# Sixteen instead of thirty-two whole fp32 weight pieces in the last projections of a hybrid decoder trunk

## What was changed

Only pieces with `j == 1` and odd `kq` stay whole: 8 in `O` and 8 in `T`; the other 16 are split. Two more split buffers are opened in columns of `u_hi`/`u_lo` for the last stretch, eight in all; the split embedding rows move out of the way. The lead is counted in pieces to be split, whole pieces left out: 5 for `M`, `V` and `O`, 7 for the first row group of `O`, 4 for `E` and `T`; a bound keeps the splits within the raw buffers. The transposed activations of even row groups are split in all four rows instead of two.

```diff
+WR_LAST = 2
...
-def schedule():
+def schedule(whole):
...
-        lead = LEAD + (WR_MORE if entry[0] in "MVOET" else 0)
-        while split[-1] < len(pieces) + lead:
+        lead = LEAD + (WR_MORE if entry[0] in "MVO" else 0) + (WR_LAST if entry[0] == "O" and entry[1] == 0 else 0) + (entry[0] in "ET")
+        while sum(w not in whole for w in range(len(pieces) + 1, split[-1] + 2)) <= lead and split[-1] < len(pieces) + RAW + RAW_MORE - 1:
             split.append(split[-1] + 1)
             order.append(("split", split[-1]))
...
-ORDER, PIECES, RAWS = schedule()
+WHOLE = {q for q, e in enumerate(schedule(set())[1]) if e[0] in "OT" and e[3] == 1 and e[1] % 2}
+ORDER, PIECES, RAWS = schedule(WHOLE)
...
-WHOLE = {q for q, e in enumerate(PIECES) if e[0] in "OT" and e[3] == 1}
+def halves(q):
+
+    return 2 if q % 2 else 4
...
-W_WIDE = PIECE_NO["M", 0] + LEAD
-W_NEXT = list(range(WR, WR + WR_MORE)) + [(W_WIDE + q) % WR for q in range(WR)]
-W_SLOT = {w: w % WR if n < W_WIDE else W_NEXT[(n - W_WIDE) % (WR + WR_MORE)]
-          for n, w in enumerate(w for w in range(len(PIECES)) if w not in WHOLE)}
+def w_slots():
+
+    out, ring = {}, list(range(WR))
+    for w in (w for w in range(len(PIECES)) if w not in WHOLE):
+        if w == PIECE_NO["M", 0] + LEAD:
+            ring = list(range(WR, WR + WR_MORE)) + ring
+        if w in LAST_FROM:
+            ring = list(range(WR + WR_MORE, WR + WR_MORE + WR_LAST)) + ring
+        out[w] = ring.pop(0)
+        ring.append(out[w])
+    return out
+
+LAST_FROM = [e[1] for e in ORDER[ORDER.index(("V", KT // 2 - 1, 1, PIECE_NO["V", KT // 2 - 1, 1])):]
+             if e[0] == "split" and e[1] not in WHOLE][:1]
+W_SLOT = w_slots()
...
             if W_OLD[w] is not None:
                 eng.wait_ge(piece_done, W_OLD[w] + 1)
+            elif W_SLOT[w] >= WR + WR_MORE:
+                product_done(eng, ("V", KT // 2 - 1, 1))
...
-                    nc.scalar.copy(u_hi[:, 4 * q:4 * q + 2, Y_COLS], y_tmp[q % 2][:, 0:2 * P].rearrange("p (a n) -> p a n", n=P)).then_inc(yt_hi, 1)
+                    n = halves(q)
+                    nc.scalar.copy(u_hi[:, 4 * q:4 * q + n, Y_COLS], y_tmp[q % 2][:, 0:n * P].rearrange("p (a n) -> p a n", n=P)).then_inc(yt_hi, 1)
```

More of the change, by code:

```diff
@@ L359, in build @@
         y_tmp = [unit(17), unit(18)]
-        y_whole, h_whole = [unit(36), unit(39)], [unit(26), unit(27)]
+        y_whole, h_whole = unit(36), unit(26)
         h_tok = unit(19, 4)
@@ L388, in build @@
         Y_COLS, H_COLS, P_COLS = slice(0, P), slice(P, 2 * P), slice(2 * P, 3 * P)
+        P_ROW = 6
         const_loaded, rows_loaded, x_again = sem("const_loaded"), sem("rows_loaded"), sem("x_again")
@@ L487, in w_at @@
                 return w_hi[:, slot, c0:c1], w_lo[:, slot, c0:c1]
-            k0 = (slot - WR) * PIECE // P
+            k0 = (slot - WR) % 2 * PIECE // P
             k = k0 + c0 // P if c1 - c0 == P else slice(k0 + c0 // P, k0 + c1 // P)
-            return u_hi[:, k, OWN_COLS], u_lo[:, k, OWN_COLS]
+            cols = OWN_COLS if slot < WR + WR_MORE else P_COLS
+            return u_hi[:, k, cols], u_lo[:, k, cols]
         def raw_for(w):
@@ L517, in whole_row @@
         def whole_row(k):
-            return k // 4 * 2 + k % 2
+            return k // 8 * 2 + k % 2
         def whole_pair(rows_of, q):
-            return rows_of[q // 2][:, q % 2 * 2 * P:q % 2 * 2 * P + 2 * P].rearrange("p (a n) -> p a n", n=P)
+            return rows_of[:, q // 2 * 2 * P:q // 2 * 2 * P + 2 * P].rearrange("p (a n) -> p a n", n=P)
         def product_done(eng, entry):
@@ L630, in whole @@
                 r, kk = whole_row(k), k % 2
-                return mm(ps, rows_of[r // 4][:, r % 4 * P:r % 4 * P + P], raw_at(RAW_NO["w", w])[:, kk * G:(kk + 1) * G],
+                return mm(ps, rows_of[:, r * P:r * P + P], raw_at(RAW_NO["w", w])[:, kk * G:(kk + 1) * G],
                           start=False, stop=stop)
@@ L840, in _ @@
                         pe.wait_ge(yt_f, b - 1)
-                        pe.wait_ge(yt_whole, b - 1)
+                        if b % 2:
+                            pe.wait_ge(yt_whole, b // 2)
                     for q in range(4):
@@ L854, in _ @@
                         pe.wait_ge(yt_lo, kq + 1)
-                        pe.wait_ge(yt_whole, kq + 1)
+                        if kq % 2:
+                            pe.wait_ge(yt_whole, kq // 2 + 1)
                     wait_piece(w)
@@ L869, in _ @@
                         pe.wait_ge(ht_f, g - 1)
-                        pe.wait_ge(ht_whole, g - 1)
+                        if g % 2:
+                            pe.wait_ge(ht_whole, g // 2)
                     for q in range(4):
@@ L884, in _ @@
                     for k in range(2):
-                        last = passes(own_ps[g % 2][:, :], u_hi[:, k, P_COLS], u_lo[:, k, P_COLS], *weights(w, k * G, k * G + G),
+                        last = passes(own_ps[g % 2][:, :], u_hi[:, P_ROW + k, H_COLS], u_lo[:, P_ROW + k, H_COLS], *weights(w, k * G, k * G + G),
                                       k == 0, k == 1)
@@ L894, in _ @@
                         pe.wait_ge(ht_lo, kq + 1)
-                        pe.wait_ge(ht_whole, kq + 1)
+                        if kq % 2:
+                            pe.wait_ge(ht_whole, kq // 2 + 1)
                     wait_piece(w)
@@ L1071, in _ @@
                     act.wait_ge(p_loaded, 16)
-                    nc.scalar.copy(u_hi[:, 0:2, P_COLS], p_t.rearrange("p (a n) -> p a n", n=P)).then_inc(p_hi, 1)
+                    nc.scalar.copy(u_hi[:, P_ROW:P_ROW + 2, H_COLS], p_t.rearrange("p (a n) -> p a n", n=P)).then_inc(p_hi, 1)
                 elif kind == "ytrH":
@@ L1088, in _ @@
                     act.wait_ge(ht_f, g + 1)
-                    nc.scalar.copy(u_hi[:, 4 * g:4 * g + 2, H_COLS], t_tmp[g % 2][:, 0:2 * P].rearrange("p (a n) -> p a n", n=P)).then_inc(ht_hi, 1)
+                    n = halves(g)
+                    nc.scalar.copy(u_hi[:, 4 * g:4 * g + n, H_COLS], t_tmp[g % 2][:, 0:n * P].rearrange("p (a n) -> p a n", n=P)).then_inc(ht_hi, 1)
                 elif kind == "hrms":
@@ L1148, in newton, with row_scale @@
                 return v.tensor_tensor(r, y0, tmp, ALU.mult)
-            def row_scale(w, k):
-                return bass.AP(w.tensor, w.offset + k, [w.ap[0], [1, 2], [0, P]])
+            def row_scale(w, k, n):
+                return bass.AP(w.tensor, w.offset + k, [w.ap[0], [1, n], [0, P]])
             def mean_square(ss):
@@ L1438, in _ @@
                     vec_e.wait_ge(p_hi, 1)
-                    v.tensor_tensor(u_lo[:, 0:2, P_COLS], p_t.rearrange("p (a n) -> p a n", n=P),
-                                    u_hi[:, 0:2, P_COLS].bitcast(F32), ALU.subtract).then_inc(p_lo, 1)
+                    v.tensor_tensor(u_lo[:, P_ROW:P_ROW + 2, H_COLS], p_t.rearrange("p (a n) -> p a n", n=P),
+                                    u_hi[:, P_ROW:P_ROW + 2, H_COLS].bitcast(F32), ALU.subtract).then_inc(p_lo, 1)
                 elif kind == "ytrF":
@@ L1445, in _ @@
                         vec_e.wait_ge(yt_lo, q - 1)
-                    y3 = y_tmp[q % 2][:, 0:2 * P].rearrange("p (a n) -> p a n", n=P)
+                    n = halves(q)
+                    y3 = y_tmp[q % 2][:, 0:n * P].rearrange("p (a n) -> p a n", n=P)
                     t3 = tr[q % 2][:, :].rearrange("p (a n) -> p a n", n=P)
-                    v.tensor_tensor(y3, t3[:, 0:2, :], row_scale(hn, 4 * q), ALU.mult).then_inc(yt_f, 1)
-                    v.tensor_tensor(whole_pair(y_whole, q), t3[:, 2:4, :], row_scale(hn, 4 * q + 2),
-                                    ALU.mult).then_inc(yt_whole, 1)
+                    v.tensor_tensor(y3, t3[:, 0:n, :], row_scale(hn, 4 * q, n), ALU.mult).then_inc(yt_f, 1)
+                    if n == 2:
+                        v.tensor_tensor(whole_pair(y_whole, q), t3[:, 2:4, :], row_scale(hn, 4 * q + 2, 2),
+                                        ALU.mult).then_inc(yt_whole, 1)
                 elif kind == "ytrL":
                     q = e[1]
-                    y3 = y_tmp[q % 2][:, 0:2 * P].rearrange("p (a n) -> p a n", n=P)
+                    n = halves(q)
+                    y3 = y_tmp[q % 2][:, 0:n * P].rearrange("p (a n) -> p a n", n=P)
                     vec_e.wait_ge(yt_hi, q + 1)
-                    v.tensor_tensor(u_lo[:, 4 * q:4 * q + 2, Y_COLS], y3, u_hi[:, 4 * q:4 * q + 2, Y_COLS].bitcast(F32),
+                    v.tensor_tensor(u_lo[:, 4 * q:4 * q + n, Y_COLS], y3, u_hi[:, 4 * q:4 * q + n, Y_COLS].bitcast(F32),
                                     ALU.subtract).then_inc(yt_lo, 1)
@@ L1467, in _ @@
                         vec_e.wait_ge(ht_lo, g - 1)
-                    h3 = t_tmp[g % 2][:, 0:2 * P].rearrange("p (a n) -> p a n", n=P)
+                    n = halves(g)
+                    h3 = t_tmp[g % 2][:, 0:n * P].rearrange("p (a n) -> p a n", n=P)
                     t3 = tr[g % 2][:, :].rearrange("p (a n) -> p a n", n=P)
```

(12 more changed lines are left out.)

## What the kernel has to compute

```python
u = rms_norm(h, norm_mix_w[i])
proj = u @ w_in[i]                                   # 2048 x 7184
...                                                  # two gated linear attentions, 8 + 4 heads
y = jnp.concatenate([y_h, y_g], axis=-1) @ w_out[i]  # 2048 x 2048
h = h + y
e = rms_norm(p[i] @ ple_proj[i], ple_norm_w[i])      # 256 x 2048
gate = jax.nn.sigmoid(rms_norm(h, ple_gate_norm_w[i]) @ ple_gate_w[i] + ple_gate_b[i])
h = h + gate * e
return rms_norm(h, final_norm_w)
```

## Where the time went without the edit

| | |
|---|---|
| time before, median of 3 runs | 853.91 us (851.41 to 854.13) |
| profiled execution, its time | 852.34 us |
| profiled execution, span of the slowest core | 850.6 us (8 cores: 845.1 to 850.6) |
| PE busy | 825.9 us (97%) |
| PEld busy | 668.3 us (79%) |
| DVE busy | 505.0 us (59%) |
| ACT busy | 397.6 us (47%) |
| HBM read | 141.36 MB |
| granted TensorE clock, mean of each core | 0.990 to 0.994 |

### Its profile

How to read it: one execution, slowest core, us unless ns; L and a number is a source line. 1 busy time by engine, 2 the same in 40 slices (tenths; PEclk the granted TensorE clock), 3 DMA queues, 4 the chain that set the end, 5 groups by cost and what they waited for, 6 DMA issues and landing times.

```text
span 850.6 us, 10135 instructions; the slowest of 8 cores (845.1 to 850.6 us)
## 1 busy us (share of the span) xinstructions
PE 825.9 (97%) x3874; PEld 668.3 (79%) x3874; DVE 505.0 (59%) x714; ACT 397.6 (47%) x572; POOL 45.4 (5%) x53
## 2 busy tenths in 40 slices
PE   7999999999999999999999999999999999999993
PEld 7787888888888888887788888888798888766651
DVE  3966655354447456765665755667767435557565
ACT  5744545242346424444545444647534343446544
POOL 0000000000000000000010110000333010000000
PEclk9999999999999999999999999999999999999997
DMA  8743242323239133553453454455652576499981
GB/s 247 249 156 120 79 172 99 124 75 99 73 101 264 58 100 122 175 195 127 146 195 129 149 176 146 149 198 198 226 170 99 173 229 224 154 316 334 328 300 50
DMA packets 39200, 143.08 MB, mean 168 GB/s; under 512 B 4528, under 2 KB 4528, under 8 KB 38768
## 3 DMA queue, kind: packets, MB, share of 16 engines
q1 hardware_dynamic: 37008, 133.22, 47.9%
q0 software_dynamic: 2144, 9.21, 3.0%
HBM read 141.36 MB, written 1.05 MB: 167 GB/s over the span
## 4 chain that ended last, share of the span: by engine, by line
PE 83%; DVE 7%; ACT 4%; DMA 3%; issue 2%; SPq 0%; ACTq 0%; DVEq 0%
PE acc L614 15%; PE acc L616 15%; PE acc L615 15%; PE own L614 8%; PE own L616 8%; PE own L615 8%; PE acc L631 2%; DVE w_lo L1177 2%; PE misc L631 2%; PE st L631 2%; DMA arena<-in_x_feat 2%; PE tr L722 1%; PE tr L823 1%; PE st L732 1%; ACT w_hi L934 1%
## 5 line engine op out<-in xcount | busy, mean ns | idle before, releaser
L1177 DVE TENSOR_TENSOR w_lo<-raw,w_hi 128x1024 fp32r<-128x1024 f32 x128 | 157.5, 1240 | 117.5 <-ACT w_hi L934 116.7
L614 PE MATMUL acc<-u_hi,w_lo 128*128 128x512 f32 x536 | 211.4, 394 | 6.0 <-DVE u_lo L1184 3.9
L616 PE MATMUL acc<-u_hi,w_hi 128*128 128x512 f32 x536 | 208.9, 390 | 0.0
L615 PE MATMUL acc<-u_lo,w_hi 128*128 128x512 f32 x536 | 208.7, 389 | 0.0
L934 ACT CAST w_hi<-raw 128x1024 fp32r<-128x1024 f32 x128 | 133.3, 1047 | 82.1 <-PE acc L616 37.4
L614 PEld LDWEIGHTS acc<-u_hi,w_lo 128*128 128x128 f32 x536 | 100.6, 188 | 30.1 <-issue 6.8
L616 PEld LDWEIGHTS acc<-u_hi,w_hi 128*128 128x128 f32 x536 | 100.6, 188 | 21.3
L615 PEld LDWEIGHTS acc<-u_lo,w_hi 128*128 128x128 f32 x536 | 100.7, 188 | 20.9 <-issue 0.7
L1177 DVE TENSOR_TENSOR w_lo<-arena,w_hi 128x1024 fp32r<-128x1024 f32 x54 | 66.7, 1240 | 32.0 <-ACT w_hi L934 31.7
L614 PE MATMUL own<-u_hi,w_lo 128*128 128x512 f32 x192 | 75.8, 395 | 0.0
L616 PE MATMUL own<-u_hi,w_hi 128*128 128x512 f32 x192 | 74.8, 390 | 0.0
(11 more groups left out here) (269 smaller groups left out, 1153.6 us busy)
## 6 DMA issues: line engine op xcount, KB each, us to landing
raw<-in_slabs SPq DMA_DIRECT2D x148, 512.0 KB, 4.7
arena<-in_slabs SPq DMA_DIRECT2D x72, 512.0 KB, 5.9
raw<-in_x_feat SPq DMA_DIRECT2D x12, 512.0 KB, 5.9
arena<-in_x_tok POOLq DMA_DIRECT2D x8, 512.0 KB, 5.8
arena<-in_x_moment SPq DMA_DIRECT2D x8, 512.0 KB, 4.5
raw<-in_x_moment SPq DMA_DIRECT2D x8, 512.0 KB, 4.0
arena<-in_x_feat SPq DMA_DIRECT2D x4, 512.0 KB, 9.7
arena<-in_rows POOLq DMA_DIRECT2D x2, 1024.0 KB, 12.1
```

What stands on the lines that cost most here:

```text
L614: mm(ps, s_lo, m_hi, start=start, stop=False)
L615: mm(ps, s_hi, m_lo, start=False, stop=False)
L616: return mm(ps, s_hi, m_hi, start=False, stop=stop)
L1177: v.tensor_tensor(lo, raw_for(w), hi.bitcast(F32), ALU.subtract).then_inc(lo_done, 1)
```

## A guess before measuring

TensorE's own work was taken to bound the last projections, barely ahead of the weight transfers. Of 5.1 us saved, about 0.7 us would be lost to late splits: 853.9 - 4.4 = 849.5 us, range 847.3 to 853.5.

## Timing with the edit

Slower: a run takes 1.2% more time than it did.

| | before | after |
|---|---|---|
| time, median of 5 runs each | 851.95 us (850.56 to 854.13) | 864.14 us (859.96 to 885.66) |
| ratio to before | | 1.0115, 95% interval 1.0092 to 1.0139 |
| profiled execution, its time | 852.34 us | 859.96 us |
| span of the slowest core (of all cores) | 850.6 us (845.1 to 850.6) | 857.9 us (853.8 to 857.9) |
| PE busy | 825.9 us | 824.3 us |

The kernel became slower by 1.15%, some 9.8 us of 851.95. The two slowest cores are different ones (core 1 before, core 3 after), so core 3 is taken in both where two moments are compared.

What follows compares the result with a forecast made beforehand.

Steps and rivals of the forecast that it cites:

- The saved work: Last projections, TensorE: sixteen pieces split instead of whole, 16 x 0.32 = 5.1 us less, all on the path.
- The added splits "off the path on average": Last projections: 16 splits add some 20 us on a VectorE 58% to 68% busy, claimed off the path on average.
- The way to a slower kernel: Last two column groups: splits queue behind closing steps and late landings, TensorE dry about 4 us each, near 857 us; slower 0.11.
- the sum allowed 0.7: Near the end of the last projections: about 0.7 us of the saving lost to late splits.
- The head start of the transfers: From 720 to 740 us: two more split buffers and earlier-freed raw buffers let transfers run some four pieces, about 6 us, further ahead.

## Review

### Why the prediction was wrong

Forecast was 849.5 us, faster; measured is a ratio of 1.0115, slower by 9.8 us.

**The main cause.** The change lets splits of weight pieces run further ahead in the one order that ScalarE and VectorE follow. That puts splits of far pieces, some with transfers that had not landed, ahead of two short VectorE steps on which TensorE's next transposition depends: the scaling of y and the residual sums. TensorE waited 3.2 us for the first and 4.8 us for the second, 11.2 us with three late splits near the end, on a core that had no such wait before; its last projections grew by 11.4 us. With the lead of the kernel before put back, and the 16 whole pieces and eight buffers kept, the ratio fell from 1.0115 to 0.9969 (0.9956 to 0.9983).

**The saved work: right in kind, a little too large.** Sixteen pieces split instead of whole were to save 5.1 us on TensorE. With the lead of the kernel before put back, TensorE was busy in the last projections for 102.8 to 103.6 us on the eight cores, against 107.55 before on a core without waits, both at a clock of 1.00: 3.9 to 4.7 us less. On the slowest core 2.7 us of waits remained, and the kernel came out 2.6 us faster. In the changed kernel itself two spells of low clock took back about as much as was saved.

**The added splits "off the path on average": the step that failed.** The prediction said that both engines work in order and that closing steps lie among the splits, and then still judged by the average, a VectorE busy 58% to 68%. The average was harmless: with the lead of the kernel before put back, VectorE did the same work in the last projections (84.2 us, against 84.6 in the changed kernel) in 105.7 us instead of 119.0, 80% busy instead of 71%, and the kernel was faster. What counts is which split stands in front of which step. The diff says it: the lead counts only pieces to be split, so the y scaling now stands behind the splits up to piece 12 instead of 8, and the first residual sum behind those up to 26 instead of 24. With only the steps moved ahead of those splits, lead and number of splits unchanged, the kernel took 867.31 us on a chip with a lower clock, on which before took 874.92. With the long lead alone, all 32 pieces whole and no split added, it took 878.99 us on that chip, with 5.4 us of waits for the residual sums.

**The way to a slower kernel: right in kind, wrong in place and chance.** It was named as splits queueing behind closing steps in the last two column groups, with a time near 857 us, and slower was given 0.11. There TensorE lost only 2.6 us on the slowest core, in two waits for splits (with a third, earlier one, 3.2 us of late splits where the sum allowed 0.7). The larger part came earlier and the other way round: short steps queued behind splits.

**The head start of the transfers: wrong.** About 6 us were expected from buffers freed earlier and two more split buffers. With nine raw buffers, piece 18 takes the buffer of piece 9, a whole piece, which comes free only when its product is done. So in both kernels the transfers run at most nine pieces ahead at each whole piece, and what they gain before the first one is lost there: the issuing queue waited 9.6 us at one stroke for a product, and on the same core the DMA share rose from 0.51 to 0.67 in 720 to 740 us and fell from 0.98 to 0.68 in 740 to 760 us. With the lead of the kernel before put back it was still only 0.72 there on the slowest core (0.82 to 0.89 on the others), and that kernel was faster, so the lost head start alone does not make the kernel slow. The loss can also feed itself: when TensorE waits, whole pieces hold their buffers, transfers go out later, and the next split is later. That share is small: with the first wait down from 3.2 to 0.4 us, by the y scaling moved ahead, the waits for the residual sums fell only from 4.8 to 4.1 us.

**Not in the sum at all: the clock.** Behind two of the waits TensorE ran at its lower clock level for a few us, 1.7 us lost each time on the slowest core. It is not the main cause: in a second set of executions two cores of the changed kernel kept a clock of 1.00 there, and their last projections still took 115.4 us, against 105.9 and 105.7 on the same cores with the lead of the kernel before.

**What stays open.** Moving only the y scaling ahead gave 1.0061 (1.0042 to 1.0080), so about half of the loss against the kernel before hangs on that one step, and 0.54 of the 1.46 points between the two leads. How the rest divides between the residual sums and the late splits at the end is open: both steps moved ahead ran only on the chip with the lower clock, without the changed kernel beside them.

### What to carry to other kernels

A prefetch lead on an engine that works in order is also a delay for every short step listed behind the prefetched work: before lengthening it, list for each step that another engine waits for which prefetched items now stand in front of it, and when their data land. Spare busy time on that engine says nothing about this. And a ring of buffers is only as far ahead as its slowest release: one buffer in four that is held until the product is done set the lead of the whole ring here (read from the order and the issuing queue's waits; no run varied it).

### What the hardware showed

A wait of 3.2 us was followed by a granted clock of 0.55 in the next 3 us, at a whole piece of 3.14 us instead of 1.73; one of 2.7 us was followed by a low clock too (0.91 over the 20 us around it), while the changed kernel with the lead of the kernel before, whose longest wait on the slowest core was 1.4 us, kept 1.00 from 720 to 820 us. Not every such wait had this price: the 3.2 us wait came on all eight cores, and on the cores 0 and 5 the clock stayed at 1.00 behind it. The Trainium skill (TensorE: Matmul & The Clock Gate, What's actually happening) puts it as "the default state is throttled, and activity releases the throttle"; the six cores on which the clock fell agree, and the other two show that the length of the wait alone does not decide it.

The saving was not the same on both chips. On the one that granted 0.95 to 0.98 of the clock, the changed kernel with the lead of the kernel before gained 0.94% (866.68 against 874.92 us), at the full clock 0.31%. TensorE waited about 1 us in all on the cores there and 2.7 us on the slowest core here; that a slower TensorE gives the transfers more time is a reading of these numbers, not tested.
